# Group normalisation of the mixing output: four buffer sets, all loads issued at once on two queues

## What was changed

There are now four sets of `fwd`, `bwd`, `gt` and `bn`; `sq`, `rs` and the two PSUM tiles stay at two. The two hardware loops' turns are written out. SyncE issues the loads of forward and backward outputs of all four blocks one after the other, without a wait, and then the four stores; one wait for all stores ends its part. GpSimd's queue issues the gate and bonus loads of all four blocks. The first addition of a block waits for its 11 loads of outputs alone, and the addition of the bonus waits for bonus and gate. The additions of blocks 2 and 3 stand on VectorE between the centring of blocks 0 and 1 and their multiplication by the root.

```diff
@@ -1100,80 +1100,103 @@
 
     nc = kit.nc
     with Stage(nc) as st:
-        sb = lambda name: [st.enter_context(nc.sbuf_tensor(f"mo_{name}{u}", [P, N], F32)) for u in range(2)]
-        sem = lambda name: [st.sem(f"mo_{name}{u}") for u in range(2)]
-        fwd, bwd, gt, bn, sq, rs = (sb(x) for x in ("fwd", "bwd", "gt", "bn", "sq", "rs"))
-        ps = [st.enter_context(nc.psum_tensor(f"mo_ps{u}", [P, 3, BANK], F32)) for u in range(2)]
+        four, two = range(4), range(2)
+        sb = lambda name, n=4: [st.enter_context(nc.sbuf_tensor(f"mo_{name}{j}", [P, N], F32)) for j in range(n)]
+        sem = lambda name: [st.sem(f"mo_{name}{j}") for j in four]
+        fwd, bwd, gt, bn = (sb(x) for x in ("fwd", "bwd", "gt", "bn"))
+        sq, rs = sb("sq", 2), sb("rs", 2)
+        ps = [st.enter_context(nc.psum_tensor(f"mo_ps{u}", [P, 3, BANK], F32)) for u in two]
         flat = [x[:, :, :].rearrange("p b c -> p (b c)")[:, 0:N] for x in ps]
-        loaded, both, mean_ps, centred, squared, var_ps, var_read, root, scaled, affine, summed, ready, stored, tiles_free = (
-            sem(x) for x in ("loaded", "both", "mean_ps", "centred", "squared", "var_ps", "var_read", "root",
-                             "scaled", "affine", "summed", "ready", "stored", "tiles_free"))
-        per_turn = 16 * 13
+        y_in, rest_in, both, mean_ps, centred, squared, var_ps, var_read, root, scaled, affine, summed, ready = (
+            sem(x) for x in ("y_in", "rest_in", "both", "mean_ps", "centred", "squared", "var_ps", "var_read", "root",
+                             "scaled", "affine", "summed", "ready"))
+        stored = st.sem("mo_stored")
         block = st.enter_context(nc.Block("mixing_out"))
 
         @block.sync
         def _(sp):
-            with sp.Fori(0, 2) as i:
-                for u in range(2):
-                    sp.wait_ge(tiles_free[u], i + 1)
-                    at = bass.ds(i * 2 + u, 1)
-                    sp.dma_start(fwd[u][:, :].rearrange("p (n t) -> p n t", t=P), y_steps[0, :, :, at, :].rearrange("n p o t -> p n (o t)")).then_inc(loaded[u], 16)
-                    for c in range(NT):
-                        sp.dma_start(bwd[u][:, c * P:(c + 1) * P], y_steps[1, STEP_OF[1][c], :, at, :].rearrange("p o t -> p (o t)")).then_inc(loaded[u], 16)
-                    sp.dma_start(gt[u][:], gate[at, :, :].rearrange("o p n -> p (o n)")).then_inc(loaded[u], 16)
-                    sp.dma_start(bn[u][:], bonus[at, :, :].rearrange("o p n -> p (o n)")).then_inc(loaded[u], 16)
-                for u in range(2):
-                    sp.wait_ge(ready[u], i + 1)
-                    sp.dma_start(y_all[bass.ds(i * 2 + u, 1), :, :].rearrange("o p n -> p (o n)"), fwd[u][:]).then_inc(stored[u], 16)
-                    sp.wait_ge(stored[u], i * 16 + 16)
-                    sp.sem_inc(tiles_free[u], 1)
+            for j in four:
+                sp.dma_start(fwd[j][:, :].rearrange("p (n t) -> p n t", t=P), y_steps[0, :, :, j, :].rearrange("n p t -> p n t")).then_inc(y_in[j], 16)
+                for c in range(NT):
+                    sp.dma_start(bwd[j][:, c * P:(c + 1) * P], y_steps[1, STEP_OF[1][c], :, j, :]).then_inc(y_in[j], 16)
+            for j in four:
+                sp.wait_ge(ready[j], 1)
+                sp.dma_start(y_all[j, :, :], fwd[j][:]).then_inc(stored, 16)
+            sp.wait_ge(stored, 64)
+
+        @block.gpsimd
+        def _(pool):
+            for j in four:
+                pool.dma_start(gt[j][:], gate[j, :, :]).then_inc(rest_in[j], 16)
+                pool.dma_start(bn[j][:], bonus[j, :, :]).then_inc(rest_in[j], 16)
 
         @block.tensor
         def _(pe):
-            with pe.Fori(0, 2) as i:
-                for ready_sem, src, out in ((both, fwd, mean_ps), (squared, sq, var_ps)):
-                    for u in range(2):
-                        pe.wait_ge(ready_sem[u], i + 1)
-                        for n, (s, e) in enumerate(SEGS):
-                            mm = nc.tensor.matmul(ps[u][:, n, 0:e - s], kit.head_ones[:], src[u][:, s:e], start=True, stop=True)
-                        mm.then_inc(out[u], 1)
+            def sums(j, before, ready_sem, src, out):
+                for free_sem in before:
+                    pe.wait_ge(free_sem, 1)
+                pe.wait_ge(ready_sem[j], 1)
+                for n, (s, e) in enumerate(SEGS):
+                    mm = nc.tensor.matmul(ps[j % 2][:, n, 0:e - s], kit.head_ones[:], src[:, s:e], start=True, stop=True)
+                mm.then_inc(out[j], 1)
+
+            for pair in two:
+                for u in two:
+                    j = 2 * pair + u
+                    sums(j, [var_read[j - 2]] if pair else [], both, fwd[j], mean_ps)
+                for u in two:
+                    j = 2 * pair + u
+                    sums(j, [centred[j]], squared, sq[u], var_ps)
 
         @block.scalar
         def _(act):
             nc.scalar.preload_act_table_set(LN_EXP)
-            with act.Fori(0, 2) as i:
-                for u in range(2):
-                    act.wait_ge(centred[u], i + 1)
-                    nc.scalar.activation(sq[u][:], fwd[u][:], ACT.Square).then_inc(squared[u], 1)
-                for u in range(2):
-                    act.wait_ge(var_ps[u], i + 1)
-                    nc.scalar.activation(rs[u][:], flat[u], ACT.Ln, scale=1.0 / 64, bias=kit.eps[:, 1:2]).then_inc(var_read[u], 1)
-                    act.wait_ge(var_read[u], i + 1)
-                    nc.scalar.activation(rs[u][:], rs[u][:], ACT.Exp, scale=-0.5).then_inc(root[u], 1)
-                for u in range(2):
-                    act.wait_ge(scaled[u], i + 1)
-                    nc.scalar.activation(fwd[u][:], fwd[u][:], ACT.Identity, scale=kit.cols[:, bass.ds(i * 2 + (u + col("ln_w")), 1)],
-                                         bias=kit.cols[:, bass.ds(i * 2 + (u + col("ln_b")), 1)]).then_inc(affine[u], 1)
+            for pair in two:
+                for u in two:
+                    j = 2 * pair + u
+                    act.wait_ge(centred[j], 1)
+                    nc.scalar.activation(sq[u][:], fwd[j][:], ACT.Square).then_inc(squared[j], 1)
+                for u in two:
+                    j = 2 * pair + u
+                    act.wait_ge(var_ps[j], 1)
+                    if pair:
+                        act.wait_ge(scaled[j - 2], 1)
+                    nc.scalar.activation(rs[u][:], flat[u], ACT.Ln, scale=1.0 / 64, bias=kit.eps[:, 1:2]).then_inc(var_read[j], 1)
+                    act.wait_ge(var_read[j], 1)
+                    nc.scalar.activation(rs[u][:], rs[u][:], ACT.Exp, scale=-0.5).then_inc(root[j], 1)
+                for u in two:
+                    j = 2 * pair + u
+                    act.wait_ge(scaled[j], 1)
+                    nc.scalar.activation(fwd[j][:], fwd[j][:], ACT.Identity, scale=kit.cols[:, col("ln_w") + j:][:, 0:1],
+                                         bias=kit.cols[:, col("ln_b") + j:][:, 0:1]).then_inc(affine[j], 1)
 
         @block.vector
         def _(dve):
-            for u in range(2):
-                dve.sem_inc(tiles_free[u], 1)
-            with dve.Fori(0, 2) as i:
-                for u in range(2):
-                    dve.wait_ge(loaded[u], i * per_turn + per_turn)
-                    nc.vector.tensor_tensor(fwd[u][:], fwd[u][:], bwd[u][:], ALU.add).then_inc(both[u], 1)
-                for u in range(2):
-                    dve.wait_ge(mean_ps[u], i + 1)
-                    nc.vector.scalar_tensor_tensor(out=fwd[u][:], in0=flat[u], scalar=-1.0 / 64, in1=fwd[u][:], op0=ALU.mult, op1=ALU.add).then_inc(centred[u], 1)
-                for u in range(2):
-                    dve.wait_ge(root[u], i + 1)
-                    nc.vector.tensor_tensor(fwd[u][:], fwd[u][:], rs[u][:], ALU.mult).then_inc(scaled[u], 1)
-                for u in range(2):
-                    dve.wait_ge(affine[u], i + 1)
-                    nc.vector.tensor_tensor(fwd[u][:], fwd[u][:], bn[u][:], ALU.add).then_inc(summed[u], 1)
-                    dve.wait_ge(summed[u], i + 1)
-                    nc.vector.tensor_tensor(fwd[u][:], fwd[u][:], gt[u][:], ALU.mult).then_inc(ready[u], 1)
+            def add(j):
+                dve.wait_ge(y_in[j], 16 * (NT + 1))
+                nc.vector.tensor_tensor(fwd[j][:], fwd[j][:], bwd[j][:], ALU.add).then_inc(both[j], 1)
+
+            for u in two:
+                add(u)
+            for pair in two:
+                for u in two:
+                    j = 2 * pair + u
+                    dve.wait_ge(mean_ps[j], 1)
+                    nc.vector.scalar_tensor_tensor(out=fwd[j][:], in0=flat[u], scalar=-1.0 / 64, in1=fwd[j][:], op0=ALU.mult, op1=ALU.add).then_inc(centred[j], 1)
+                if pair == 0:
+                    for u in two:
+                        add(2 + u)
+                for u in two:
+                    j = 2 * pair + u
+                    dve.wait_ge(root[j], 1)
```

(8 more changed lines are left out.)

## The computation

```python
def rwkv7_mix(p, s0, mu, w0, w2, a0, a2, g2, k_k, k_a, r_k, ln_w, ln_b):
    ...
    s_f, y_f = rwkv7_scan(s0[0], r_h, w_h[:, :, 0], kd[:, :, 0], v_h, -kk, bd[:, :, 0], False)
    s_b, y_b = rwkv7_scan(s0[1], r_h, w_h[:, :, 1], kd[:, :, 1], v_h, -kk, bd[:, :, 1], True)
    ...
```

## Baseline

| | |
|---|---|
| median of 3 runs | 4553.24 us (4545.65 to 4554.65) |
| profiled execution | 4544.07 us, span 4542.5 us |
| granted TensorE clock, mean over the span | 0.888 |
| TensorE busy | 83% |
| VectorE busy | 33% |
| ScalarE busy | 18% |
| GpSimd busy | 8% |
| DMA, mean over the span | 123 GB/s |

### Profiler output for the unedited kernel

How to read it: one execution, slowest core, us unless ns; L and a number is a source line. 1 busy time by engine, 2 the same in 40 slices (tenths; PEclk the granted TensorE clock), 3 DMA queues, 4 the chain that set the end, 5 groups by cost and what they waited for, 6 DMA issues and landing times. The chain is left out here.

```text
span 4542.5 us, 65858 instructions
## 1 busy us (share of the span) xinstructions
PE 3785.6 (83%) x27974; PEld 2693.5 (59%) x27974; DVE 1513.0 (33%) x2735; ACT 818.6 (18%) x1295; POOL 381.9 (8%) x487
## 2 busy tenths in 40 slices
PE   4996356999999378888877798999995889899995
PEld 1883124888888135555556445777773554476774
DVE  2433445666665234444443310111014421011112
ACT  2113341111111242223310311000003021100001
POOL 0000000111100040000000013000002001200001
PEclk7997667999998688888878898999996989999997
DMA  5224763110100473000013104766642110667654
GB/s 208 81 78 149 252 222 124 52 58 33 56 35 7 144 285 133 2 2 2 0 49 105 58 14 168 251 208 224 224 172 102 41 62 19 230 232 243 230 196 184
DMA packets 278369, 560.42 MB, mean 123 GB/s; under 512 B 18496, under 2 KB 119376, under 8 KB 275296
## 3 DMA queue, kind: packets, MB, share of 16 engines
q1 hardware_dynamic: 230080, 381.02, 24.9%
q0 software_dynamic: 48032, 175.66, 10.2%
HBM read 409.40 MB, written 147.23 MB: 123 GB/s over the span
## 5 line engine op out<-in xcount | busy, mean ns | idle before, releaser
L2118 PEld LDWEIGHTS experts_ps<-experts_xt,experts_wg 128*128 128x128 f32 x2176 | 329.8, 195 | 29.9 <-issue 27.5
L2118 PE MATMUL experts_ps<-experts_xt,experts_wg 128*128 128x192 f32 (+2 forms) x2176 | 342.8, 317 | 4.1 <-ACT experts_xt L2191 2.1
L2118 PE MATMUL experts_ps<-experts_xt,experts_wu 128*128 128x192 f32 (+2 forms) x2176 | 330.9, 310 | 0.0
L2118 PEld LDWEIGHTS experts_ps<-experts_xt,experts_wu 128*128 128x128 f32 x2176 | 322.7, 190 | 0.0
L2147 PE MATMUL experts_ps<-experts_wd,experts_hid 128*128 128x512 f32 x512 | 251.3, 648 | 1.5 <-issue 1.5
L1368 PEld LDWEIGHTS at_ps<-at_v_tok,at_prob_t 128*128 128x128 f32 x1344 | 188.9, 222 | 96.9 <-DVE at_rot_sin L1502 56.1
L1368 PE MATMUL at_ps<-at_v_tok,at_prob_t 128*128 (+1 forms) x1344 | 195.7, 308 | 56.1 <-DVE at_rot_sin L1502 42.6
L2238 DVE TENSOR_TENSOR experts_hid<-experts_act_g,experts_ps 128x384 f32<-128x384 f32 (+1 forms) x64 | 33.3, 521 | 549.1 <-PE experts_ps L2118 314.9
L1497 DVE COPY at_prob_t<-at_ps 128x512 f32<-128x512 f32 (+1 forms) x208 | 116.9, 586 | 268.1 <-PE at_ps L1363 266.5
L1395 PE MATMUL at_ps<-at_nrm 96*128 96x512 f32 (+1 forms) x416 | 201.4, 626 | 3.4 <-DVE at_nrm L1505 3.4
L870 PE MATMUL ms_ps<-ms_small_t,ms_t 64*64 64x64 f32 x3200 | 189.9, 220 | 0.0
(11 more groups left out here) (356 smaller groups left out, 6324.7 us busy)
## 6 DMA issues: line engine op xcount, KB each, us to landing
experts_wg<-in_moe_gate SPq DMA_DIRECT2D x34, 2048.0 KB, 8.7
experts_wu<-in_moe_up SPq DMA_DIRECT2D x34, 2048.0 KB, 13.7
experts_wd<-in_moe_down SPq DMA_DIRECT2D x34, 2048.0 KB, 10.3
mi_mod_w<-in_mod_w POOLq DMA_DIRECT2D x16, 2048.0 KB, 10.0
steps<-mi_kinds SPq DMA_DIRECT2D x80, 320.0 KB, 4.6
ms_data<-steps SPq DMA_DIRECT2D x20, 1280.0 KB, 9.0
xb<-at_zero POOLq DMA_DIRECT2D x44, 512.0 KB, 21.6
yb<-at_zero POOLq DMA_DIRECT2D x44, 512.0 KB, 57.3
```

The lines of the kernel that those rows point to most:

```text
L2118: mm = nc.tensor.matmul(to[:, f, 0:cols], w[:, k, at], xt[:, k, 0:cols], start=k == 0, stop=k == KD - 1)
```

## A guess before measuring

The stage was taken as bound by the row load, compute, store, load, compute; overlapping the loads ends it at 1546.3, 30 us earlier, less 3 us for small waits: 27 us, so 4526 us, range 4513 to 4540.

## On the chip

Faster: a run takes 0.63% less time than it did.

The changed kernel takes 4522.55 us (median of 4 runs, 4522.09 to 4527.65); the kernel before, on the same chip, 4553.94 us (4545.65 to 4555.3). The ratio is 0.9937, with a 95% interval of 0.992 to 0.9955: it is 0.45 to 0.8% faster, 20 to 36 us. The profiled executions differ by 21.8 us in span (4542.5 and 4520.7 us), and there the difference can be placed. The next fences have the windows view of both kernels, for everything up to the end of the scan, the stage, and everything after it; the columns are stretch, length, busy us of TensorE, its weight loads, VectorE, ScalarE and GpSimd, then granted clock, DMA share and GB/s.

A forecast was written before the change was run, and what follows sets the result against it.

The forecast's parts named there:

- The sum for the stage: Stage between two barriers: it ends at 1546.3, 30 us earlier, less 3 us for small waits, so 27 us gained.
- the second pair's loads no longer wait for the first pair's stores: Stage's loads: with that wait taken away, all 10.5 MB of loads run in one stretch.
- All loads in 34 us, the last output at 1519: Stage's loads: 305 GB/s gives 34 us for everything, to 1524; outputs alone 24 us, to 1513; last output put at 1519.
- SyncE's own pace: Output loads: SyncE's issue paces them, 5.1 us for ten loads, about 6 us a block, so 24 us, to 1513.
- Seven VectorE operations between block 3's addition and the second pair: VectorE, in order: block 3's addition and six first-pair operations, seven of 1.49 us, to 1529.5, before block 2 is centred.
- these early additions: VectorE: blocks 2 and 3's additions make the first pair wait for late outputs, holding the gain down; included in the sum.
- The tail: Stage's end: from block 3's centring at 1531 the rest lasts 15.3 us as before, ending at 1546.3.
- The margin: Stage's sum: 3 us taken off for small VectorE and ScalarE waits and slower start of GpSimd's queue loads, leaving 27 us.
- The strongest way to a slower kernel: Long later stages: granted clock, 0.888, falls 1.5%, costing 45 us, ending about 4571 us; chance of slower 0.03.

## Afterwards

### Why the prediction was right, and where its terms were off

The prediction was 4526 us, 27 us less than before, with a range of 4513 to 4540; 4522.55 us was measured. The direction, the range and the mechanism held. The sum for the stage was off by about 4 us: 27 were forecast and 22.8 found in the profiles.

**What carries the gain.** The forecast was that the second pair's loads no longer wait for the first pair's stores. That is the main cause: with the four buffer sets made two again, and the rest of the change kept, the stage took 82.4 us instead of 68.8, and the kernel was only 0.16% faster than before (ratio 0.9984, 0.9974 to 0.9994) instead of 0.63% (0.55% against the same executions of the kernel before). So 13.6 of the stage's 22.8 us came with the four sets. With four sets, but VectorE's additions of blocks 2 and 3 moved behind the first pair as two sets force it to do, the stage took 71.4 us: 11.0 of the 13.6 us come with the second pair's loads no longer waiting, and 2.6 with the early place of these additions. The other 9.2 us come without four sets, from what the forecast did not price by itself. In the kernel with two sets the addition of block 3 started 12.8 us after the second pair's first load was issued, where it took 20.0 us before; the first addition no longer waited for gate and bonus, and these were loaded beside the stores on GpSimd's queue. How the 9.2 us divide between the narrower wait and the second queue is not shown.

**All loads in 34 us, the last output at 1519.** The rate held over the whole stretch: 305 GB/s were taken, 308 measured, the mean of 351 in the first 19.4 us and 250 in the rest. The step that was mis-sized is the place of the outputs in that stretch. The forecast put the last output midway between SyncE's own pace (24 us) and the end of all loads (34 us), at about 30 us; block 3 was added 34.1 us after the first load, so 4.3 us later. Gate and bonus did not share the DMA engines evenly with the outputs, they went first: in the first 19 us they moved 5.24 MB and the outputs 1.58 MB. With gate and bonus issued from SyncE's queue behind the outputs, and nothing else changed, block 3 was added after 23.4 us, SyncE's own pace, and the stage took 58.3 us, 10.5 less. Why GpSimd's queue got the larger part is not shown. The two queues differ in the size of their packets in the profile (4.5 KB on average against 0.5 KB) and also in kind (the profile calls GpSimd's software_dynamic and SyncE's hardware_dynamic), and no run separates the two. The Trainium skill, "DMA: Bandwidth & Descriptors", section "Queues, rings and completion order", says that each DMA engine goes round between the queues that have work, one whole packet (typically some 9 to 17 descriptors) at a time. The larger share in bytes for the queue with the larger packets fits that, but the packet counts in that stretch, 1152 against 3252, are not equal; no run here varied the packet size, or shows that a packet of the profile is one of these packets. The Trainium skill, "DMA: Bandwidth & Descriptors", section "Issuing engines are not separate DMA queues", says that issuing from several engines at once only saves the time of issue. Here it saved none that mattered, and gate and bonus, issued at once beside the outputs, cost 10.5 us against the one queue in the order of need; gate and bonus on GpSimd's queue behind the outputs were not tried.

**Seven VectorE operations between block 3's addition and the second pair.** VectorE takes its work in order, so the forecast put the addition of block 3 and six operations of the first pair, 10.5 us, ahead of the second pair's first centring; measured were 10.4 (1521.79 to 1532.15). That these early additions hold up the first pair is so, by 2.1 us; with them moved behind the first pair, the stage took 71.4 us instead of 68.8, so their place is a gain of 2.6 us all the same; the forecast had named it only as a limit on the gain.

**The tail.** From the start of the second centring to the end 15.3 us were forecast, the kernel before's own; 18.6 were measured (1533.5 to 1552.12). Two things were missed. The two centrings now run back to back, so the first sums of squares start 1.5 us behind the start of the second one instead of 0.3 us ahead of it. And TensorE had paused for 9.3 us ahead of those sums; the clock granted in their first 5 us was 0.57 of full speed, so mostly its lower level of 1.2 GHz, and from their start to the end it took 17.0 us. In the kernel before, the same part took 15.6 us, with the sums at 0.96, nearly the full 2.4 GHz; with the additions of blocks 2 and 3 moved behind the first pair, where TensorE had paused for only 0.8 us, 15.0 us, with the sums at 1.00. The windows view of the changed kernel's sums and, after it, of the kernel before's, with the line of the timeline that shows where the latter start:

```profile
1535.00:1540.00 5.00, 4.92 (x8) 2.53 (x9) 0.03 (x1) 1.69 (x2) 0.00 (x0) 0.57 0.00 0
```

```profile
1561.00:1566.70 5.70, 5.01 (x13) 2.17 (x12) 1.50 (x2) 3.80 (x4) 0.00 (x0) 0.96 0.00 0
```

```profile
1561.10 2.49 PE L1138 MATMUL mo_ps<-mo_sq,head_ones 128*128 128x512 f32 x6
```

With spare matmuls that kept TensorE busy up to the sums, these took 4.46 us for both blocks instead of 6.61, and from their start to the end it took 14.9 us instead of 17.0. So TensorE's idle time ahead of them cost some 2.1 of the tail's 3.3 us, and the rest is what the order of work makes. The spare matmuls ran too long to gain anything themselves: they put off the start of the sums, and the stage took 74.6 us.

**The margin.** 3 us had been taken off for small waits and for a slower start of loads from GpSimd's queue. Such a start is not seen to have cost anything: GpSimd's first load went out 0.5 us behind SyncE's first, and its loads overtook the outputs. The two terms above need 7.6 us (4.3 and 3.3). Before the 3 us the sum stood at 30.3; less 7.6 that is 22.7, nearly the 22.8 that the stage gained. That the measured median lies as near as 3 us to the forecast, and below it, is luck: the stage gained 4 us less than forecast, and the difference of the medians, 31 us, is larger than the 22 us that the profiled executions show. Against the thirteen later executions of the kernel before it is 25 us; the interval of the ratio, 20 to 36 us, holds all of these.

**The strongest way to a slower kernel** was a lower granted clock in the long stages behind. It did not come: 0.90 before and after, and those stages took 2961.6 and 2964.2 us.

### What to carry to other kernels

Where a stage loads, computes, stores and loads again, look for the wait that ties the next loads to the last stores; here buffers enough to drop it gave 11.0 us, and the order of additions that they allow 2.6 more, without one instruction less of work. Put loads in the order in which they are wanted, on one queue if its issue keeps up: here loads that were wanted last, issued at once on a second queue, overtook those that the first operation waited for, and the bytes per second went up (308 against 228 GB/s) while the kernel waited longer. Ask of each wait whether it covers more than its operation reads.

### What the runs showed of the hardware

SyncE's issue was held up while GpSimd's queue had loads in flight: block 1's ten loads of 64 KB took 15.5 us to issue beside 5.24 MB of them, 9.9 us beside 2.6 MB, and 4.9 us without; behind gate and bonus of block 0 on its own queue, in the kernel before, 6.6 us. What holds it up is not shown. A matmul of f32 operands runs as two instructions: 20 of them of 512 columns appear as 40, 17.3 us in all at a granted clock of 1.00. After a pause of 9.3 us TensorE's next sums began at a granted clock of 0.57 over 5 us (and at 0.50 after 9.6 us, with all loads on one queue); after one of 0.8 us they ran at 1.00.
